# SyncE issues the loads of dense U rows, each before the store two places back; GpSimd keeps the gathers

## The diff under test

SP now issues each load of a U row, on the same queue as its stores. Its order is load of row r + 2, the two stores of row r, and in the gates part the store of the gates behind each second row. The semaphores of the loads are taken fresh for the phase. GpSimd's program holds only the gathers.

```diff
--- before.py
+++ after.py
@@ -1163,7 +1163,7 @@
         self.ur, self.ge = sb("aur", [P, 2, KD, P]), sb("age", [P, 2, HW])
         self.uhi, self.ulo = sb("auhi", [P, 2, KD, P], F32R), sb("aulo", [P, 2, KD, P], F32R)
         self.pa = [ctx.enter_context(nc.psum_tensor(f"apa{tag}{i}", [P, HALF], F32)) for i in range(2)]
-        self.u_in = [one.start(rows // 2) for one in keep.soft[0:2]]
+        self.u_in = [sem(f"au_in{tag}{i}") for i in range(2)]
         self.uhi_done, self.ulo_done = (Steps(sem(n + tag), 2) for n in ("auhi_done", "aulo_done"))
         self.a_mm, self.ge_done = Steps(sem("aa_mm" + tag), 4), Steps(sem("age_done" + tag), 2)
         self.ge_out = [Steps(sem(f"age_out{tag}{h}"), 1, 16) for h in range(2)]
@@ -1175,7 +1175,7 @@
     def load(self, eng, r, p, row):
 
         eng.wait_ge(self.ulo_done.sem, self.ulo_done.free(r))
-        eng.dma_start(self.ur[:, p], self.u[bass.ds(row, 1)].rearrange("o p k e -> (o p) k e")).then_inc(self.u_in[p].sem, 16)
+        eng.dma_start(self.ur[:, p], self.u[bass.ds(row, 1)].rearrange("o p k e -> (o p) k e")).then_inc(self.u_in[p], 16)
 
     def store(self, eng, r, a):
         for h in range(2):
@@ -1198,7 +1198,7 @@
 
     def cut_high(self, act, r, p, at):
 
-        act.wait_ge(self.u_in[p].sem, self.u_in[p].value(at))
+        act.wait_ge(self.u_in[p], at)
         act.wait_ge(self.a_mm.sem, self.a_mm.free(r * 2 + 1))
         act.activation(self.uhi[:, p], self.ur[:, p], ACT.Copy).then_inc(self.uhi_done.sem, 1)
 
@@ -1308,19 +1308,10 @@
         with nc.Block() as block:
             @block.gpsimd
             def _(pool):
-                A.open(pool)
                 few.row_used.open(pool)
                 for steps in (hot_done, g_mm, g_cp, *st_out):
                     steps.open(pool)
 
-                def load(r, p):
-                    A.load(pool, r, p, r)
-
-                for j in range(2):
-                    load(j, j)
-                for f in range(FEW):
-                    for j in range(R):
-                        load(f * R + (j + 2), j % 2)
                 pool.wait_ge(index_done, FEW)
                 with pool.Fori(0, DT // 2) as turn:
                     for h in range(2):
@@ -1328,9 +1319,6 @@
                         few.choose(pool, d, h, d * RING)
                         for i in range(RING):
                             few.gather(pool, table, d, h, i)
-                            load(d * R + (FEW * R + i + 2), i % 2)
-                        for j in range(RING, R):
-                            load(d * R + (FEW * R + j + 2), j % 2)
 
                 def block_rows(turn):
                     for half in range(2):
@@ -1339,35 +1327,40 @@
                         few.choose(pool, batch, half, batch * RING)
                         for i in range(RING):
                             few.gather(pool, table, batch, half, i)
-                            if i % 2 == 0:
-                                load(b * 2 + (ROW_GATE + 2 + i // 2), i // 2)
 
                 blocks(pool, block_rows)
 
-                def rest_rows(turn, last, rows):
+                with pool.Fori(0, WITH) as turn:
                     for p in range(2):
-                        if not last:
-                            load(turn * 2 + (ROW_REST + 2 + p), p)
-                        if rows:
-                            batch = turn * BATCHES + (BEFORE // RING + p)
-                            few.gather_all(pool, table, batch, p, batch * RING)
-
-                rest(pool, rest_rows)
+                        batch = turn * BATCHES + (BEFORE // RING + p)
+                        few.gather_all(pool, table, batch, p, batch * RING)
 
             @block.sync
             def _(sp):
-                with sp.Fori(0, ROW_GATE) as r:
+                A.open(sp)
+
+                def row(r, p):
+                    A.load(sp, r + 2, p, r + 2)
                     A.store(sp, r, r)
+
+                for p in range(2):
+                    A.load(sp, p, p, p)
+                with sp.Fori(0, ROW_GATE // 2) as turn:
+                    for p in range(2):
+                        row(turn * 2 + p, p)
                 with sp.Fori(0, NB // 2) as turn:
                     for half in range(2):
                         b = turn * 2 + half
                         for j in range(ROWS_BLOCK):
-                            A.store(sp, b * 2 + (ROW_GATE + j), b * 2 + (ROW_GATE + j))
+                            row(b * 2 + (ROW_GATE + j), j)
 
                         sp.wait_ge(g_cp.sem, g_cp.done(b * NG + (NG - 1)))
                         sp.dma_start(gv[:, :, bass.ds(b * BT, BT)],
                                      stage[:, :, half * BT:(half + 1) * BT]).then_inc(st_out[half].sem, 16)
-                with sp.Fori(ROW_REST, NKEYS) as r:
+                with sp.Fori(0, TURNS - 1) as turn:
+                    for p in range(2):
+                        row(turn * 2 + (ROW_REST + p), p)
+                for r in range(NKEYS - 2, NKEYS):
                     A.store(sp, r, r)
                 for half in range(2):
                     sp.wait_ge(st_out[half].sem, st_out[half].done(NB // 2 - 1))
```

## What the kernel has to compute

```python
def peer_ffn(h, w_query, sub_keys, expert_u, expert_v):
    def block(xb):
        qy = (xb @ w_query).reshape(PEER_BLOCK, PEER_HEADS, 2, PEER_DQ // 2)
        s = jnp.einsum('phcd,hckd->phck', qy, sub_keys).astype(f32)
        top_s, top_i = lax.top_k(s, PEER_TOPK)
        ...
        gate = jax.nn.softmax(best_s, axis=-1)
        u = expert_u[experts]
        v = expert_v[experts]
        act = jax.nn.gelu(jnp.einsum('pd,phkd->phk', xb, u), approximate=False)
        return jnp.einsum('phk,phkd->pd', (gate * act.astype(f32)).astype(xb.dtype), v)

    return lax.map(block, blocks).reshape(B, S, D)
```

## The kernel as it stood

| what | value |
|---|---|
| time, median of 3 runs | 4189.27 us (4187.87 to 4195.79) |
| profiled execution: time, span | 4188.74 us, 4187.1 us |
| `rows_phase`, from first to last row | about 1715 to 3056 us |
| of it: beside the search / the gates / the rest | to about 2120 / 2570 / 3056 us |
| TensorE busy over the whole span | 3567.0 us (85%) |
| VectorE busy | 2641.1 us (63%) |
| GpSimd busy | 855.4 us (20%) |
| granted TensorE clock, mean | 0.906 |
| queue q0 (software): bytes, share of 16 engines | 368.10 MB, 25.4% |
| queue q1 (hardware): bytes, share of 16 engines | 354.18 MB, 25.7% |

### One profiled run, no edit

How to read it: one execution, slowest core, us unless ns; L and a number is a source line. 1 busy time by engine, 2 the same in 40 slices (tenths; PEclk the granted TensorE clock), 3 DMA queues, 4 the chain that set the end, 5 groups by cost and what they waited for, 6 DMA issues and landing times. The chain is left out here.

```text
span 4187.1 us, 60632 instructions
## 1 busy us (share of the span) xinstructions
PE 3567.0 (85%) x19108; PEld 3177.3 (76%) x19108; DVE 2641.1 (63%) x5073; ACT 1107.5 (26%) x1512; POOL 855.4 (20%) x900
## 2 busy tenths in 40 slices
PE   7399994555586589799998987999969999999996
PEld 1399994554575478699988887999968888888885
DVE  0322216565543368788889986666447777777776
ACT  0200003443321222222245553222222222222221
POOL 0000001011010000011111112666423333333331
PEclk9699995665697699899999999999989999999998
DMA  6222210000042211244458888999758778788785
GB/s 242 95 95 94 95 59 26 28 14 28 0 128 84 76 60 45 73 146 146 150 158 232 230 218 249 332 338 337 255 200 293 284 289 292 281 292 289 285 292 202
DMA packets 436805, 736.09 MB, mean 176 GB/s; under 512 B 222850, under 2 KB 274258, under 8 KB 433618
## 3 DMA queue, kind: packets, MB, share of 16 engines
q1 hardware_dynamic: 332052, 354.18, 25.7%
q0 software_dynamic: 98304, 368.10, 25.4%
q10 hardware_dynamic: 6336, 12.58, 0.8%
HBM read 605.75 MB, written 129.00 MB: 175 GB/s over the span
## 5 line engine op out<-in xcount | busy, mean ns | idle before, releaser
L330 PE MATMUL apab<-h2hi,auhib 128*128 128x384 f32 x2048 | 708.2, 346 | 66.1 <-DVEq L60 45.4
L331 PE MATMUL apab<-h2lo,auhib 128*128 128x384 f32 x2048 | 689.0, 336 | 0.0
L332 PE MATMUL apab<-h2hi,aulob 128*128 128x384 f32 x2048 | 689.0, 336 | 0.0
L1129 POOL DMA_INDIRECT vrow<-in_expert_v,fw_now x256 | 317.8, 1241 | 712.0 <-DVE acc L1155 697.4
L330 PEld LDWEIGHTS apab<-h2hi,auhib 128*128 128x128 f32 x2048 | 388.5, 190 | 74.0 <-ACT ageb L1213 34.5
L331 PEld LDWEIGHTS apab<-h2lo,auhib 128*128 128x128 f32 x2048 | 388.4, 190 | 0.0
L332 PEld LDWEIGHTS apab<-h2hi,aulob 128*128 128x128 f32 x2048 | 387.4, 189 | 0.0
L1732 PE MATMUL eheld<-vhi,Hhi 128*128 128x512 f32 x768 | 303.0, 395 | 32.2 <-DVE Hlo L1690 32.2
L330 PE MATMUL gpyi<-gwhii,hhi 128*128 128x304 f32 x1024 | 310.8, 303 | 20.6 <-DVE gwloi L378 20.6
L1155 DVE SCALAR_TENSOR_TENSOR acc<-vrow,fw_share,acc 128x1024 f32<-128x1024 f32 x256 | 327.2, 1279 | 0.0
L332 PE MATMUL gpyi<-gwhii,hlo 128*128 128x304 f32 x1024 | 310.1, 303 | 0.0
(11 more groups left out here) (267 smaller groups left out, 7201.8 us busy)
## 6 DMA issues: line engine op xcount, KB each, us to landing
aurb<-in_expert_u POOLq DMA_DIRECT2D x128, 512.0 KB
vraw<-in_expert_v SPq DMA_DIRECT2D x128, 512.0 KB, 3.6
ahead_dram<-ageb SPq DMA_DIRECT2D x256, 192.0 KB
gates_dram<-arena SPq DMA_DIRECT2D x12, 4096.0 KB, 24.4
ga<-ahead_dram SPq DMA_DIRECT2D x128, 384.0 KB, 5.4
gr<-gates_dram SPq DMA_DIRECT2D x128, 384.0 KB, 5.9
gwi<-in_w_in POOLq DMA_DIRECT2D x16, 1216.0 KB
proj_dram<-gyi SPq DMA_DIRECT2D x128, 152.0 KB, 1.8
```

The lines of the kernel that those rows point to most:

```text
L330: pe.matmul(out, lhi, rhi, start=(k == 0), stop=False)
L331: pe.matmul(out, lhi, rlo, start=False, stop=False)
L332: return pe.matmul(out, llo, rhi, start=False, stop=(k == n - 1))
L1129: pool.indirect_dma_start(self.ring[i], None, table, bass.IndirectOffsetOnAxis(ap=self.now[:, h, i:i + 1], axis=0)).then_inc(self.row_in[i ...
```

## Forecast, written ahead of the run

Gate blocks were taken as bound by VectorE and TensorE together, with ScalarE serving both, the other parts as close to TensorE-bound. A loss of 44 us, less 2 to 4 us from the gathers, led to 4231 us, range 4203 to 4272.

## On the chip

Change in run time: +0.92%.

The kernel after takes 4230.4 us in the median (4228.4 to 4231.9) against 4191.4 us for the kernel before on the same chip: ratio 1.0092, 95% interval 1.0075 to 1.0110, so about 39 us slower. Its profiled execution has a span of 4226.7 us.

The account below looks back on a forecast made before the run.

Parts of the forecast that it names:

- The queue serves in order, so the load comes late: Gate blocks, SP's queue: the row load issued behind the 4 MB gates' store waits for it, so ScalarE's high cut stops.
- Late by 7.5 us: Gate blocks: the high cut comes 6 to 8 us late, by the median 24.4 + 3 - 19.85 = 7.5 us.
- 4 us lost in a block, 44 in all: Gate blocks: after 3 to 4 us given back, 4 us lost in each of 11 blocks, 44 us.
- the spare tenth of both engines: Gate blocks: VectorE and TensorE, busy about 409 of 450 us; their slack and the buffers return 3 to 4 us a block.
- No gain for the gate blocks from freeing GpSimd: Gate blocks: GpSimd was called no bottleneck, so taking the row loads off it was given no gain there.
- 2 to 4 us back beside the gathers: Outside the gate blocks: gathers, freed from loads ahead of them, may return 2 to 4 us.
- The way to the other side: Gates drain in little over 20 us, loads just in time, gathers part gains: about 4180 us; faster by over 0.2%: 0.07.

## Review

### Why the prediction was right in its outcome, and which of its steps missed

The main cause of the 39 us is the place of one load in SP's queue. In each gate block SP issues the load of a U row just behind the 4 MB store of the gates. The issue of that load, which is needed about 20 us later, alone takes 19.5 to 21.4 us there, and the cut that needs it starts 25.1 to 26.9 us after the store's issue. ScalarE's high cut waits, eleven times, 58.6 us in all. With the same load issued just ahead of the store, and nothing else moved in the blocks, the eleven block periods fell from 432.8 to 383.1 us and the kernel from 4230.4 to 4188.3 us.

- **The queue serves in order, so the load comes late: right.** The prediction took this from the last gates' store before the change, behind which a small store held the Gelu for 24.7 us. Mere sharing of bandwidth is excluded by the kernel before the change: there GpSimd issued a load on its own queue 8.4 us after the gates' store, and this load and the two gathers behind it had moved their 1.57 MB within 18.9 us of the store's issue, while the store itself landed at 24.3 us. With the load issued by ScalarE on its own queue, 0.7 to 1.0 us ahead of the store, no cut waited in the eleven blocks and the kernel took 4182.9 us. The Trainium skill, "DMA: Bandwidth & Descriptors", section "Queues, rings and completion order", has each DMA engine take the descriptors of one ring in ring order, and gives SP and ScalarE rings of their own on the same 16 engines. The traces agree: in SP's queue behind the store the load kept the cut waiting until 25 us or more after the store's issue, and in another queue it was in time.
- **Late by 7.5 us: a little too much.** The forecast added the store's usual 24.4 us and 3 us for the load. Measured were 25.05 to 26.87 us from the issue of the store to the cut, and a wait of 5.3 us in the mean. No landing of the store is on record after the change; if it still took 24.4 us, the load trailed it by 1 to 2.5 us instead of 3, by that estimate.
- **4 us lost in a block, 44 in all: the net is near, by errors that cancelled.** Measured against the kernel before, eleven periods grew by 37.4 us, 3.4 a block. But the late load itself costs 49.7 us, 4.5 a block, counted against the same kernel with the load ahead of the store. The forecast had the buffers and the spare tenth of both engines give back 3 to 4 us of a wait of 7.5; of the 5.3 us measured only 0.8 came back. Part of the loss is TensorE's clock, which the forecast left out of its sum: after one wait, in which TensorE was busy for 0.42 of 4 us, the granted clock was 0.61 over the next 4 us, and over 400 us of blocks it was 0.94 against 1.00 with the load ahead. The runs don't separate the clock's share from the wait's.
- **No gain for the gate blocks from freeing GpSimd: missed, some 12 us.** Before, GpSimd stood for up to 20.0 us at a load that waited for the low cut, with gathers behind it, and then started everything at once. Ordering the gathers ahead of the loads in the kernel before, and nothing else, gave 4174.2 us against 4190.1 (ratio 0.9968, 0.9955 to 0.9980) and blocks of 381.3 us instead of 395.4. The change gives that too, and hides it under its own loss.
- **2 to 4 us back beside the gathers: missed, and of the other sign.** Rows 76 to 120 took 392.9 us after the change and 385.7 before. With the loads of that part back on GpSimd they took 385.5. Where the gate blocks didn't stall, the same placement cost more: 401.5 against 384.7 us. Of the seven kernels, the three with these loads on SP's queue took 392.9 to 401.5 us for the stretch, and the four with them on GpSimd's 384.7 to 386.6. In the slower kernels VectorE waits longer for single gathered rows (up to 4.5 us, against 2.4 with the loads back on GpSimd), and TensorE for the low cut that stands behind them (18.2 us in all, against 11.7). That loads in a queue of their own take the engines' time from the gathers, where they used to stand in line with them, fits this but was only argued.
- **The way to the other side,** that the gates drain in time for the load, did not happen: the cut came 25.05 us or more after the store's issue where 20 were to be had.

So the sum of the forecast, 44 less 2 to 4, met the measured 39 (39.6 between the profiled executions) with 50 us of loss in the blocks, 12 us of unseen gain there, and 7 us of loss where a gain was expected, less 7 us at the start and just behind the last block, and 2 us more elsewhere. That the number came so near is luck; that the load comes late behind the store, and that this decides, is not.

### What to carry to other kernels

Before a load joins a queue, look at what the same engine issues just ahead of it: here one store of 4 MB in short runs held the next transfer of the same queue for some 25 us. If the load's buffer is already free, issue it ahead of the large store, or from another engine. In the same way it paid here to put the transfers that must wait for a semaphore behind those that are ready; that reordering alone was worth 16 us, and a change of the issuing engine can look useful only because it brings the reordering with it.

### What the runs showed of the hardware beyond expectation

- Behind the 4 MB store the issue of the next DMA on SP's queue took 20.08 us on the sequencer (19.51 to 21.41 us in eleven blocks), where it otherwise takes 0.35 us. SP issued nothing else in that time; the two stores of Gelu results that stand next in its program followed at 2270.99 us, 0.3 us after the load's issue had ended.
- A single wait of TensorE of 3.7 us was followed by a fall of the granted clock to its lower level (1.2 GHz) for most of the next 4 us (mean 0.61). Of ten such waits in 400 us, of 3.3 to 4.1 us each, nine were followed by a fall, and the mean over the 400 us was 0.94; behind the one of 3.55 us that ended at 2473.9 us the clock stayed at 1.00.
- VectorE's stands of 2.6 to 3.4 us at the end of its loop came only in the kernel before, four times in the 400 us, where GpSimd started a load and two gathers together, and not with GpSimd's order changed; no semaphore is named for them.
